# Attention's weighted sums move three units behind the scores and into a bank of their own, and the constants are loaded behind the input

**Trace summary.** One profiled execution on the slowest core, in us unless ns is written; L12 is line 12 of the kernel. 1 busy time (PEld: TensorE's weight loads), 2 busy tenths in 40 slices (PEclk: granted clock), 3 DMA queues, 4 the chain that ended last, 5 costly groups with the idle time before them and its releaser, 6 DMA issues.

```text
span 2855.5 us, 30205 instructions
## 1 busy us (share of the span) xinstructions
PE 2537.2 (89%) x11608; PEld 2028.2 (71%) x11608; DVE 1498.2 (52%) x2845; ACT 829.9 (29%) x1709; POOL 1286.9 (45%) x724
## 2 busy tenths in 40 slices
PE   5987897999988998999999989988888879899996
PEld 3765676777766777777777777766666767788885
DVE  4245536565555377246665377144455563656545
ACT  1032313444432122035453122033344421222211
POOL 3521243334334555564444545542343335566663
PEclk7997898999999999999999999999999999999998
DMA  4622322223222222442322223431222213233332
GB/s 129 200 83 59 92 74 74 78 74 85 83 69 60 81 81 68 132 119 83 100 76 67 81 74 96 120 91 55 75 78 82 60 45 96 89 96 115 105 90 74
DMA packets 336065, 249.01 MB, mean 87 GB/s; under 512 B 37358, under 2 KB 306994, under 8 KB 335922
## 3 DMA queue, kind: packets, MB, share of 16 engines
q1 hardware_dynamic: 310384, 210.99, 25.1%
q10 hardware_dynamic: 25538, 36.09, 4.8%
HBM read 226.32 MB, written 20.71 MB: 87 GB/s over the span
## 4 chain that ended last, share of the span: by engine, by line
PE 68%; DVE 17%; ACT 5%; issue 3%; DMA 2%; ACTq 2%; POOL 2%; SPq 0%; DVEq 0%
PE psum L709 40%; PE psum L933 13%; PE psum L803 5%; PE psum L739 3%; PE psum L760 2%; PE psum L791 2%; DVE conv L1299 2%; DVE conv L1302 2%; DVE room L1194 2%; ACT conv L1123 2%; POOL w_lo L687 1%; ACTq L969 1%; DMA w_raw<-in_w_o 1%; DVE room L1218 1%; DVE mid L1458 1%
## 5 line engine op out<-in xcount | busy, mean ns | idle before, releaser
L685 POOL CAST w_hi<-w_raw 128x1024 fp32r<-128x1024 f32 x360 | 404.4, 1123 | 1499.6 <-DMA w_raw<-in_w_up 849.6
L687 POOL TENSOR_TENSOR w_lo<-w_raw,w_hi 128x1024 fp32r<-128x1024 f32 x360 | 887.5, 2465 | 28.9
L709 PE MATMUL psum<-x_hi,w_hi 128*128 128x512 f32 x2048 | 855.6, 418 | 43.2 <-POOL w_lo L687 21.9
L709 PE MATMUL psum<-x_hi,w_lo 128*128 128x512 f32 x2048 | 820.0, 400 | 0.0
L709 PE MATMUL psum<-x_lo,w_hi 128*128 128x512 f32 x2048 | 819.2, 400 | 0.0
L709 PEld LDWEIGHTS psum<-x_hi,w_hi 128*128 128x128 f32 x2048 | 398.9, 195 | 136.3 <-POOL w_lo L687 29.0
L933 PE MATMUL psum<-hid,w_hi 128*128 128x512 f32 x1408 | 458.4, 407 | 11.9 <-DVE x_res L1501 11.7
L709 PEld LDWEIGHTS psum<-x_hi,w_lo 128*128 128x128 f32 x2048 | 396.6, 194 | 88.6
L709 PEld LDWEIGHTS psum<-x_lo,w_hi 128*128 128x128 f32 x2048 | 399.0, 195 | 75.0 <-issue 2.5
L1299 DVE SCALAR_TENSOR_TENSOR conv<-psum,prm_all,conv 128x511 f32<-128x511 f32 x176 | 131.7, 748 | 413.4 <-ACT conv L1123 413.3
L933 PEld LDWEIGHTS psum<-hid,w_hi 128*128 128x128 f32 x1408 | 264.4, 195 | 68.2 <-DVE x_res L1501 15.8
(11 more groups left out here) (126 smaller groups left out, 2379.1 us busy)
## 6 DMA issues: line engine op xcount, KB each, us to landing
w_raw<-in_w_up SPq DMA_DIRECT2D x176, 512.0 KB, 4.0
w_raw<-in_w_down SPq DMA_DIRECT2D x88, 512.0 KB, 3.5
w_raw<-in_w_in SPq DMA_DIRECT2D x36, 512.0 KB, 3.9
w_raw<-in_w_o SPq DMA_DIRECT2D x32, 512.0 KB, 4.0
qk_scratch<-stage_qk SPq DMA_DIRECT2D x48, 256.0 KB, 3.4
q_stack<-qk_scratch ACTq DMA_DIRECT2D x72, 128.0 KB, 2.7
k_stack<-qk_scratch ACTq DMA_DIRECT2D x36, 256.0 KB, 4.8
w_raw<-in_w_in SPq DMA_DIRECT2D x16, 384.0 KB, 3.4
```

What stands on the lines that cost most here:

```text
L685: nc.gpsimd.tensor_copy(w_hi[:, slot, :], w_raw[:, slot, :]).then_inc(s["w_high"], 1)
L687: nc.gpsimd.tensor_tensor(w_lo[:, slot, :], w_raw[:, slot, :], w_hi[:, slot, :].bitcast(F32), ALU.subtract).then_inc(s["w_ready"], 1)
L709: mm = nc.tensor.matmul(o, w, v[:, k, :], start=(k == 0 and w is wh and v is x_hi[h]), stop=(k == KT - 1 and w is wl))
```

**Timings so far.**

- median of 3 runs: 2864.14 us (2856.29 to 2866.09)
- the profiled execution's own time: 2857.7 us
- its span, first to last instruction: 2855.5 us
- busy: PE, DVE, POOL, ACT: 2537.2, 1498.2, 1286.9, 829.9 us
- mean granted clock of TensorE: 0.946 of full speed

**Computes.**

```
for l in range(2):
    h = x @ w_in[l]                               # split into aq, ak, av, bq, bk, bv, cx
    oa = swa_sink_attention(aq, ak, av, a_sink[l], bias_a)      # 6 heads of 64, a band of 128 keys, a sink
    ob = diff_attention(bq, bk, bv, lam, lam_init, subln_g, bias_table_b)
         # 6 heads: w = softmax(map 0) - lam * softmax(map 1), o = w @ v, then an rms norm of each head
    oc = multiscale_pool(cx, c_pool_w[l], c_scale[l])
    x = layer_norm(ALPHA * x + concat(oa, ob, oc) @ w_o[l], ln1_g[l], ln1_b[l])
    x = layer_norm(ALPHA * x + conv_gated_mlp(x, w_up[l], conv_w[l], conv_b[l], w_down[l]), ln2_g[l], ln2_b[l])
```

**Patch.**

- **Lag.** `LAG` is gone: in both halves AT comes two units behind the scores and AV three. AW now stands ahead of AV in the list, and so DVE makes the weights of a unit before it reads the sums of an older one.
- **Sums in the second bank.** AV writes into the second bank of tb (columns from 512) and has semaphores of its own, `pv` and `o_read`. AT no longer waits for DVE to have read the sums, except where its unit is wider than 512, since its transposes then reach into the second bank: there it waits for `o_read` of the unit before. AV waits for ACT's copy of its own unit's transposes and for `o_read` of the unit before.
- **Buffers.** The exponentials of half 1 now have three buffers for map 0 and one for map 1 (two of each before), so A2 on DVE waits for the weights of the unit before. Half 0 has four of each, as before.
- **Planner.** Shares: A1, A2, AW 0.3 to 0.4 at the base, AV 0.4 to 0.6, the first c0 4 to 5, the first LO 3 to 6, the first O 3 to 4, the first M 3 to 7 and the other M 3 to 2.
- **Start.** ACT issues the constants after its copies of the first four X tiles, 19 transfers instead of 30, the two layers of a parameter in one; DVE waits for them in PR, which now stands behind the third projected tile. SP loads the first weight tile between the second and the third input tile, and the pool ratio, with a semaphore of its own.
- **Feed-forward.** In U, DVE runs `taps` before `product` of the tile before, not behind it.

```diff
 def attend(l, h):
-    lag = LAG[h]
     out = [("AS", l, h)] * ((l, h) == (0, 1)) + [("AL", l, h)]
-    for u in range(UNITS + lag + 1):
+    for u in range(UNITS + 3):
         if u < UNITS:
             out.append(("A1", l, h, u))
-        if u > lag:
-            out.append(("AV", l, h, u - lag - 1))
         if 1 <= u <= UNITS:
             out.append(("AW", l, h, u - 1))
+        if u >= 3:
+            out.append(("AV", l, h, u - 3))
         if u < UNITS and h == 1 and unit_of(u)[0] == "b":
             out.append(("A2", l, h, u))
-        if lag <= u < UNITS + lag:
-            out.append(("AT", l, h, u - lag))
+        if 2 <= u < UNITS + 2:
+            out.append(("AT", l, h, u - 2))
...
-        return 0.3 + 0.6 * wide * (2 if kind == "A1" and e[2] == 0 and unit_of(e[3])[0] == "b" else 1) + 4.0 * (e[3:] == (0,) and kind == "A1")
+        both = 2 if kind == "A1" and e[2] == 0 and unit_of(e[3])[0] == "b" else 1
+        return 0.4 + 0.6 * wide * both + 4.0 * (kind == "A1" and e[3] == 0)
     if kind == "P":
-        return 4.0 if e[3] == "c0" else 0.5
+        return 5.0 if e[3] == "c0" else 0.5
     if kind == "LO":
-        return 3.0 if e[4] == 0 else 2.5
+        return 6.0 if e[4] == 0 else 2.5
     if kind == "O":
-        return 3.0 if e[3] == 0 else 0.5
-    return {"AV": 0.4, "AT": 0.6, "V": 0.5, "MR": 2.0, "M": 3.0, "LM": 2.0, "LE": 2.0, "LF": 1.5}.get(kind, 1.0)
+        return 4.0 if e[3] == 0 else 0.5
+    if kind == "M":
+        return 7.0 if e[3] == 0 else 2.0
+    return {"AV": 0.6, "AT": 0.6, "V": 0.5, "MR": 2.0, "LM": 2.0, "LE": 2.0, "LF": 1.5}.get(kind, 1.0)
...
-    out = [("X", 0, i) for i in range(HT)] + first[:2] + [("PR",)] + first[2:3] + bias[:6] + first[3:4] + bias[6:]
-    out += [("N", 0)] + first[4:6] + [("N", 1)] + first[6:9] + [("N", 2)] + first[9:11] + [("N", 3)]
+    out = [("X", 0, i) for i in range(HT)] + first[:3] + [("PR",)] + first[3:4] + bias[:6] + first[4:5] + bias[6:]
+    out += [("N", 0)] + first[5:6] + [("N", 1)] + first[6:9] + [("N", 2)] + first[9:11] + [("N", 3)]
...
+        def e_of(h, u, m, width):
+            at = (u % 4 * 2 + m) * HALF if h == 0 else (u % 3 if m == 0 else 3) * S
+            return e_buf[h][:, at:at + width]
...
             def weights_turned(e):
                 take(e)
+                if u >= 1 and width_of(h, u)[1] > HALF:
+                    pe.wait_ge(s["o_read"], after(("AV", l, h, u - 1), "o_read"))
...
             def sums(e):
-                take(e)
+                pe.wait_ge(s["tb_free"], after(("AT", l, h, u), "tb_free"))
+                if u >= 1:
+                    pe.wait_ge(s["o_read"], after(("AV", l, h, u - 1), "o_read"))
                 for b in range(width // P):
-                    mm = nc.tensor.matmul(wide("tb")[:, 0:HD], turned_w[h][:, b * P:(b + 1) * P], v_all[:, lo + b, at:at + HD],
+                    mm = nc.tensor.matmul(wide("tb")[:, HALF:HALF + HD], turned_w[h][:, b * P:(b + 1) * P], v_all[:, lo + b, at:at + HD],
                                           start=(b == 0), stop=(b == width // P - 1))
-                mm.then_inc(s["tb_full"], 1)
+                mm.then_inc(s["pv"], 1)
...
+            for t in range(HT):
+                sp.dma_start(x_in[0][:, t, :], x_rows[t]).then_inc(x_landed[t], 16)
+                if t == 1:
+                    fill(0)
+                    filled[0] = 1
             fill_free(None)
+            sp.dma_start(ratio, pool_ratio.rearrange("p (c t) -> p c t", c=2)).then_inc(s["ratio_in"], 16)
...
                     nc.scalar.copy(x_res[h][:, :, cut], src)
                     nc.scalar.copy(x_hi[h][:, :, cut], src).then_inc(s[r + "_free"], 1)
+                    if (h, i) == (0, HT - 1):
+                        constants()
...
                     if kind_e == "A2":
+                        if u >= 1:
+                            dve.wait_ge(s["weights"], after(("AW", l, h, u - 1), "weights"))
                         logits_of(e, u, 1, o, True)
...
                 elif kind == "PR":
+                    constants()
                     dve.wait_ge(s["tb_full"], after(e, "tb_full"))
...
+                    taps(e)
                     if v == 0 and f > 0:
                         product(l, h, f - 1)
-                    taps(e)
                     if v == 1 and f > 0:
                         low_hidden(h, f - 1, before(e, "hid_high"))
```

More of the change, by code:

```diff
@@ L225, in ring_of @@
         return "sb"
[L226 removed]
+    if kind == "AT":
         return "tb"
@@ L512, in encoder @@
             room = over(f"room{h}", hi_at[h], 8192)[:, :]
-            e_buf[h] = room[:, 0:4096].rearrange("p (u m c) -> p u m c", u=2 * LAG[h], m=2)
+            e_buf[h] = room[:, 0:4096]
             turned_w[h] = room[:, 4096:5120]
@@ L815, in _ @@
                     if e[1] == 0:
-                        pe.wait_ge(s["small"], 16 * 10)
+                        pe.wait_ge(s["small"], 16 * 9)
                         pe.wait_ge(s["rep_ready"], 1)
@@ L938, in _, with constants @@
         def _(act):
-            act.dma_start(rb, rel_bias[:, :]).then_inc(s["small"], 16)
-            act.dma_start(oh, onehot[:, :]).then_inc(s["small"], 16)
-            act.dma_start(prm_all[:, :, SINK:SINK + A_HEADS], a_sink.partition_broadcast(P)).then_inc(s["small"], 16)
-            for n, v in enumerate((lam_q1, lam_k1, lam_q2, lam_k2)):
-                act.dma_start(lam_in[:, :, n, :], v.partition_broadcast(P)).then_inc(s["small"], 16)
-            for l in range(DEPTH):
-                rows = [(0, 0, conv_w[l].rearrange("t (n c) -> (t n) c", c=P)[0:88]),
-                        (88, 0, ln1_g[l].rearrange("(n c) -> n c", c=P)),
-                        (96, 0, ln1_b[l].rearrange("(n c) -> n c", c=P)),
-                        (104, 0, ln2_g[l].rearrange("(n c) -> n c", c=P)),
-                        (112, 0, ln2_b[l].rearrange("(n c) -> n c", c=P)),
-                        (0, 1, conv_w[l].rearrange("t (n c) -> (t n) c", c=P)[88:132]),
-                        (44, 1, conv_b[l].rearrange("(n c) -> n c", c=P)),
-                        (88, 1, c_scale[l].rearrange("(n c) -> n c", c=P))]
+            def constants():
+                act.dma_start(rb, rel_bias[:, :]).then_inc(s["small"], 16)
+                act.dma_start(oh, onehot[:, :]).then_inc(s["small"], 16)
+                act.dma_start(prm_all[:, :, SINK:SINK + A_HEADS], a_sink.partition_broadcast(P)).then_inc(s["small"], 16)
+                for n, v in enumerate((lam_q1, lam_k1, lam_q2, lam_k2)):
+                    act.dma_start(lam_in[:, :, n, :], v.partition_broadcast(P)).then_inc(s["small"], 16)
+                rows = [(0, 0, conv_w.rearrange("l t (n c) -> (t n) l c", c=P)[0:88]),
+                        (88, 0, ln1_g.rearrange("l (n c) -> n l c", c=P)),
+                        (96, 0, ln1_b.rearrange("l (n c) -> n l c", c=P)),
+                        (104, 0, ln2_g.rearrange("l (n c) -> n l c", c=P)),
+                        (112, 0, ln2_b.rearrange("l (n c) -> n l c", c=P)),
+                        (0, 1, conv_w.rearrange("l t (n c) -> (t n) l c", c=P)[88:132]),
+                        (44, 1, conv_b.rearrange("l (n c) -> n l c", c=P)),
+                        (88, 1, c_scale.rearrange("l (n c) -> n l c", c=P))]
@@ L1231, in attention @@
                     at = HD * head + (A_W if kind == "b" else 0)
-                    dve.wait_ge(s["tb_full"], after(e, "tb_full"))
-                    nc.vector.tensor_scalar(o_tok[h][:, t, at:at + HD], wide("tb")[:, 0:HD], ust[:, u % 8, 6:7], None,
-                                            ALU.mult).then_inc(s["tb_free"], 1)
+                    dve.wait_ge(s["pv"], after(e, "pv"))
+                    nc.vector.tensor_scalar(o_tok[h][:, t, at:at + HD], wide("tb")[:, HALF:HALF + HD], ust[:, u % 8, 6:7],
+                                            None, ALU.mult).then_inc(s["o_read"], 1)
                 else:
@@ L1246, in roots @@
             def roots(l, h):
-                dve.wait_ge(s["tb_free"], after(("AV", l, h, UNITS - 1), "tb_free"))
+                dve.wait_ge(s["o_read"], after(("AV", l, h, UNITS - 1), "o_read"))
                 o = o_tok[h][:, :, A_W:]
```

48 lines of the change are left out of this document (23 added, 25 removed).

**After the run.** Faster: a run takes 4.8% less time than it did.

The changed kernel takes 2726.68 us (median of four runs, 2722.91 to 2728.70) beside 2865.11 us for the kernel before on the same chip (2856.29 to 2868.31): a ratio of 0.952, interval 0.9496 to 0.9544, so 138 us faster. The forecast was 2699, so the kernel came out 28 us above it: 7 of these are the kernel before, which the sum took at 2857.7, and 20 are gain that did not come (138 of 159). The profiled execution took 2728.35 us, its span 2726.5 at a mean granted clock of 0.961 (before 2855.5 at 0.946).

A forecast was written before the change was run, and what follows sets the result against it. PE was taken as the engine to follow, its gaps being chain waits that go with a lower clock. 43 + 64 + 27 + 20 + 15 - 10 = 159 us off 2857.7 gave 2699; 8 in 10 for 2640 to 2790.

The forecast's parts named there:

- Feed-forward (cost): In U, taps ahead of product makes ACT wait 2.4 us each time; 10 us lost, between nothing and 158.
- Half 1, a unit more of lag: Second and fourth attention: longer lag removes PE's waits for weights and ACT's copy; 64 of 87.2 us gained.
- The differential units' 22 us: Half 1: waits of wide units' AT for weights; 11 of 22 us gained, as DVE's reading now stands behind AW.
- the second rival: Half 1: wide units keep their waits, AT tied to AW through DVE's reading; 2740 us, chance 0.17.
- Half 0, 43 us: First and third attention: second bank frees AT from DVE's reading of sums; 43 of 54.7 us of waits gained.
- The clock, 15 us: Attention stretches: with about half the idle time gone, less time at low clock; 15 us gained, between 0 and 37.
- Mixing and norms, 27 us: Larger planner shares put more dense work ahead of the first M and first LO; 27 us gained.
- The start, 20 us: ACT's copies of X no longer wait behind constants, so dense work begins at 18.2 us; 20 us gained.
- The rival that was slower: Half 1: reading of sums becomes the new bound for 48 wide units; 2880 us at 3.8 us each, chance 0.06.
- The signs named ahead: Right: first dense matmul near 18 us, named AT waits gone, M and LO waits near half, first attention's clock above 0.93.

The follow-up runs named there:

- run 7: Kernel before with only the attention part: new order, lag, second bank and buffers; shares, start and product order old: 2712.76 us.
- run 4: Changed kernel with the planner's shares as before; order, bank and start as changed: 2745.01 us.
- run 3: Changed kernel with the whole start as before: constants first on ACT, four input tiles ahead of the first weight tile: 2741.63 us.
- run 2: Changed kernel with product ahead of taps in U again, as before the change: 2685.39 us.
- run 8: Kernel before with one edit, taps ahead of product in U: 2938.82 us.
- Run 6: Changed kernel with half 1 at its old lag, AT one unit behind the scores and AV two; AW ahead of AV and second bank stay: 2716.30 us.
- run 1: Changed kernel with AV ahead of AW in the list again, everything else as changed: 2779.05 us.
- Run 11: Changed kernel with product ahead of taps and, on DVE alone in half 1, the sums read ahead of making the weights: 2681.02 us.
- run 5: Changed kernel with the sums back in the first bank of tb, order, lag and buffers as changed: 2894.38 us.

**Why the prediction was right or wrong.**

The direction and most places were right, and the time lies in the range. That the sum came within 28 us is in part luck: one cost was mis-sized by 31 us, and attention gave more than its terms, for another reason in part than the one given. By the runs, the attention part alone gave 149 us (run 7), where the sum had 43 + 64 + 15 = 122 with the whole clock; the shares gave 18 (run 4) of 27, the start 15 (run 3) of 20, and the feed-forward cost 41 (run 2) instead of 10: 149 + 18 + 15 - 41 = 141, against 138 measured.

- **Feed-forward (cost): the step that was mis-sized.** "From nothing to 66 x 2.4 = 158 us if it all fell on PE beside attention; I take 10." It is 41 us in the changed kernel (run 2) and 77 in the old order (run 8). ACT's waiting itself was not far off: up to the end of the fourth attention it is 201 us in 62 waits, 116 us of it beside attention, where the sum had at most 158. What was wrong is the part of it that reaches PE. The reason for 10, that "ACT has the time", looked at ACT's busy share and not at the queues: DVE stands at the taps for ACT's tap, and the logits behind them come later (run 2). With 41 in place of 10 the sum is 2730; that this is so near 2727 is luck, since the other terms' errors cancel.
- **Half 1, a unit more of lag: right waits, half a cause.** The 33 us of L1223's waits did go, all 35.2. Run 6 takes the lag back and keeps the swap of AW and AV, and they stay away (6.7); run 1 takes the swap back and keeps the lag, and they stay away too. In the changed kernel either is enough: with the swap, the sums and their share stand between a unit's weights and its AT. For the copy the step's reason held and its size was low: 24.7 of 30.0 went where 20 were taken, and run 1 brings 40 back by the swap alone.
- **The differential units' 22 us, of which I took 11:** none was gained. These AT now wait 34.1 us, in 26 places, for the reading: the second rival's mechanism. The Trainium skill, "PSUM — Partial Sum Buffer", section "PSUM bank collisions raise a hardware error", has it that a guard goes by bank. The kernel's does, and so the wide units stay tied; no run here leaves the guard out. The rest of that rival's price did not follow, since AV's wait for the copy went all the same. Run 11 removes 17 us of the wait, and the logits take over 14 of them.
- **Half 0, 43 us:** L791's wait for L1233 vanished as said. Of the 54.7 us, 29.2 are left at AV, 14.8 for the reading and 14.4 for the copy, and the scores' waits came on top with 7.8: PE's idle time in the two stretches fell from 57.0 to 37.5 us, 20 rather than 43, and the stretches by 29.7. Run 7, with 0.9 us left in the third attention, shows what the bank and the order can do without the later taps and the larger shares at M and LO.
- **The clock, 15 us: too little.** PE did its matmuls in 37.9 us less, just above its upper bound of 37. Idle time was over-sized in return: 43 + 64 + 27 + 20 - 10 = 144 against 91.1.
- **Mixing and norms, 27 us:** PE's waits at M and LO fell from 54.6 to 28.4 and the stretches by 27.1. But the shares are worth 18 (run 4): without them these stretches are 37 us longer and the attentions 21 shorter, where the sum had 5 for what "the later M and all of attention" lose. The longest M wait left, 7.7 us, is for DVE's low part of the mixed heads (L1288).
- **The start, 20 us:** dense work began 19.4 us earlier, at 19.15 where the sum had 18.2, and 15 stayed (run 3). The rows below, of the timeline of the start after, show where 4.4 were lost:

```profile
7.36 1.01 ACT L1058 COPY x_res<-psum 128x1024 f32<-128x1024 f32 x1 [5.34 <-PE psum L849]
...
19.15 0.79 PE L719 MATMUL psum<-x_hi,w_hi 128*128 128x512 f32 x1 [5.68 <-DVE x_lo L1405]
...
24.65 0.44 ACTq L974 DMA_DIRECT2D area<-in_mask_b  x1
...
47.04 0.94 DVE L1351 COPY area<-area 32x1536 f32<-32x1536 f32 x1
...
48.08 4.17 PE L834 MATMUL psum<-area 32*128 32x384 f32 x6 [4.37 <-issue]
```

The constants were in time: the last left at 24.65, and the bias copy, at 47.04, waited for none. It stands on DVE behind the windows of the pooled tile (the pooling branch's sums, L1174 to L1189) and ends at 47.98, and PE starts R at 48.08 after 4.37 us of standing. My cover, the fourth tile, was there; what I left out is what stands ahead of the copy on DVE. The first dense matmul, too, waited for DVE, for its low part of X: the mean of 6.53 / 4 = 1.6 us hid one of 3.13 us among three of 1.21, and in the new start the fourth took 3.35.
- **The rival that was slower** (the reading as the new bound in half 1, 3.8 us a unit) has its wait in the trace, 34.1 us in 26 of the 48 units, 1.3 us each, far from its point. In the first bank the same chain does turn the change into a loss (run 5).
- **The signs named ahead:** the first dense matmul (19.15), the two waits that were to go, those at M and LO (52% left) and the first attention's stretch (169.6) came out as said. The clock of the first attention is 0.92, not above 0.93, and the wide AT waits longer for the reading (34.1) than before for the weights (22.0), which was a sign of being wrong.

**What to carry to other kernels.**

Price a swap in an in-order queue by everything that stands behind it on both engines, the waits of the partner included, not by the busy share: a tensor multiply moved behind two others cost 41 and 77 us where its own work is 0.9 us. Two edits that each move a wait to the other's place must be priced together; the bank alone gave 16 us, the order without it lost, both gave 149. And when PE's idle time goes, the granted clock may rise and the matmuls themselves get faster: here from 0.946 to 0.961, and by 38 us on top of 91.

**What the runs showed of the hardware that I had not expected.**

The windows ahead of the bias copy were slow for a reason of their own. DVE's multiply of 64x16 numbers (L1187) takes 0.17 us at five of its eight places, 0.92 us at one, and 2.25 and 2.23 us at two. DVE's timeline after:

```profile
30.17 0.17 DVE L1187 TENSOR_TENSOR pool_rows<-pool_rows,ratio 64x16 f32<-64x16 f32 x1
...
39.69 2.25 DVE L1187 TENSOR_TENSOR pool_rows<-pool_rows,ratio 64x16 f32<-64x16 f32 x1
...
43.45 2.23 DVE L1187 TENSOR_TENSOR pool_rows<-pool_rows,ratio 64x16 f32<-64x16 f32 x1
```

and POOL's:

```profile
39.20 2.72 POOL L697 TENSOR_TENSOR w_lo<-w_raw,w_hi 128x1024 fp32r<-128x1024 f32 x1
...
42.98 2.67 POOL L697 TENSOR_TENSOR w_lo<-w_raw,w_hi 128x1024 fp32r<-128x1024 f32 x1
```

Both of the long ones start while POOL subtracts a weight tile and end 0.02 and 0.03 us after it (41.94 and 45.68 against 41.92 and 45.65); the 0.17 us one ran with POOL idle. The kernel before has such multiplies too, 2.20 and 2.25 us at L1170. DVE's low part of X, whose end lets the first dense matmul start, shows the same, 1.21 us when undisturbed:

```profile
14.82 3.20 POOL L697 TENSOR_TENSOR w_lo<-w_raw,w_hi 128x1024 fp32r<-128x1024 f32 x1
...
15.74 3.35 DVE L1405 TENSOR_TENSOR x_lo<-x_res,x_hi 128x1024 fp32r<-128x1024 f32 x1
```

It ends 1.08 us after POOL's (19.09 against 18.01), about its own time. The Trainium skill, "SBUF — State Buffer", section "SBUF: two separate sides", says that a DVE instruction with two inputs in SBUF and a GpSimd instruction that reads SBUF hold the port pair exclusively, so that the later one waits for the whole of the earlier. These rows agree. No run here moved POOL's work away, so how much of the start it costs was not tried.
